# Two-block transformer kernel: the second block's mixer input projections from full-precision to three single-pass products of rounded parts

## The chip, the cores and the metric

The kernel runs on one core of one Trainium2 chip. The metric is the device time of one execution in microseconds. A core has TensorE (PE, with weight loads shown apart as PEld), VectorE (DVE), ScalarE (ACT), GpSimd (POOL) and SyncE (SP), which issues the DMAs of this kernel. Each engine works through its own list of instructions in order, and waits on semaphores written by hand.

## The reference, cut to what matters

The program computes two blocks on 256 tokens of width 1024, all in fp32. The first has three attention branches and a mixture of 32 experts. The second has two layers, and the change lies in their mixers:

```python
def even_mixer(x, w_in, w_out, rel_bias):
    h = x @ w_in
    q_r, k_r, v_r, g_r, q_d, k_d, v_d = jnp.split(h, list(EVEN_SPLITS), axis=-1)
    ...
def odd_mixer(x, w_in, gate_b, conv_w, w_out):
    h = x @ w_in
    qk, v, o, gates = jnp.split(h, list(ODD_SPLITS), axis=-1)
    qk = jax.nn.silu(causal_dwconv(qk, conv_w))
    ...
def second_block(x, ...):
    for layer in range(2):
        mix = even_mixer(...) if layer % 2 == 0 else odd_mixer(...)
        x = layer_norm(DEEPNORM_ALPHA * x + mix, ...)
        x = layer_norm(DEEPNORM_ALPHA * x + conv_ffn(x, ...), ...)
```

The input projections `x @ w_in` have 3584 columns in the even mixer and 4104 in the odd one.

## The kernel before, in words

**Weights.** The second block's weights come as panels of 1024 x 512 (2 MB), each into one of four ring buffers (`ring`, 4096 columns of 128 partitions, part of the tensor `lower`). SyncE issues the load of a panel when the last job that reads the panel four before it is done (`load_panel`, L931 issues it). In the trace all of the ring, the constants, the residual rows and the statistics are named `lower`, everything else `upper`.

**Jobs.** The order of a mixer's work is a list, `jobs`, written out by hand. A job is some products on PE (`run_job`) into one of the PSUM banks and its emptying by ACT or DVE (`empty_job` on each). All three engines walk the same list. PE signals `job_done`, and the emptying engine `job_empty`. PE starts job n after job n-2 is emptied in the even mixer, and after job n-4 in the odd mixer.

The jobs that the change touches are these:
- `b_feature` (16 in the even mixer) and `conv` (16 in the odd one): 128 output features for 256 tokens, 8 products with 128x128 of weights against `xT` (128x256), L1643.
- `b_token` (6 in the even mixer, 8 in the odd one): 128 tokens by 512 features, 8 products with 128x128 of `xT` against a weight row of 512, L1648.

An fp32 product is shown as two records of a weight load and a matmul, so a job has 16 records on PE.

**Even mixer.** Four `xt` jobs turn the normalized rows into `xT` (PE L1639; ACT empties at L1157, DVE at L2447). Then come eight features (q and k of the dilated attention) and two tokens (its v). After them, eight steps interleave the rest with the dilated attention: in each step PE has the scores of one unit, two to three jobs and the turn and value products of earlier units. The jobs are eight features (q and k of the retention) each followed by a `swap` job (PE L1652, DVE L2457 to L2459), two tokens (v), and the retention's scores and values. DVE has the row maximum and the normalization of a unit, ACT its exponentials (L1063). The two last tokens (g) end the projections.

**Odd mixer.** After the first feed-forward comes the same `xt` (ACT L1159, DVE L2449), then four tokens (v), between them the gates, and four `row_spread` jobs (PE L1694, DVE L2489, L2490). The exponentials of the gates follow (DVE L2517 to L2520, ACT L1105, L1106). Sixteen `conv` jobs follow. DVE makes each one's convolution from PSUM (L2469 once, L2471 three times), ACT its tanh (L1110), and DVE finishes it one conv later (L2343, `finish_conv`). From the ninth conv on the mLSTM units lie between them (scores L1700 and DVE L2497, turns L1706, values L1711). Four tokens (o), mixed with the last units, end the projections.

**What ACT does for a conv**, from `empty_job`:

```python
                if jb["kind"] == "conv":
                    o_ = jb["order"]
                    empty(act, n)
                    act.activation(conv_t[:, o_ % 2, :], conv_acc[:, o_ % 2, :], ACT.Tanh, scale=0.5).then_inc(conv_tanh, 1)
```

**Feed-forward.** It already works with rounded parts, in the type fp32r. ACT rounds 128x1024 of weights (L1340, L1345), DVE subtracts to get the remainder (L2878, L2883), and PE adds three products, high x high, high x low and low x high (L2175 with 128x256, L2188 with 128x512).

**Around it.** GpSimd copies expert weights while the experts run (L1003). After the last expert DVE adds the experts' sums to the residual (L2759, L2763) and normalizes (L2773), and six filler products keep PE busy (L1465).

## Time and profile before

| | |
|---|---|
| median of 3 runs | 2134.96 us (2131.45 to 2135.23) |
| profiled execution, span from first to last instruction | 2132.1 us |
| mean granted TensorE clock | 0.954 of full speed |
| PE busy | 1919.8 us |
| DVE busy | 766.9 us |
| ACT busy | 459.3 us |
| second block, from the first even projection to the end | 1382.9 to 2132.1 us |

No time is given for the profiled execution beside its span. The span is 2.9 us under the median and inside the three runs' range, so that both count as one level. The table's busy times are of the whole program. What an engine can still take up is read stage by stage. A busy row in a grouped list gives the time in which the group's engine had any of its instructions under way, and the mean duration of one is longer than its share, since neighbours overlap.

### The profile page before, as it was taken

What the parts mean: (1) busy time and instruction counts of PE and PEld (TensorE: products, weight loads), DVE (VectorE), ACT (ScalarE), POOL (GpSimd) and SP (SyncE); (2) the same over time, 40 slices, a digit from 0 to 9 for tenths busy, and PEclk for the clock granted to TensorE, in tenths of its full rate; (3) what the DMA queues carried; (4) which work ended last, traced back from release to release, by engine and by line L of the source; (5) the groups of instructions that cost most, each with busy time, mean ns of one, the idle gap of its engine ahead of it and who ended that gap; (6) DMA issues with size and microseconds to landing.
All of it is one profiled execution on the core that took longest, in us unless ns stands there. A gap on an engine that the chain in (4) does not pass through costs nothing.

```text
span 2132.1 us, 29136 instructions
## 1 busy us (share of the span) xinstructions
PE 1919.8 (90%) x10850; PEld 1100.1 (52%) x10851; DVE 766.9 (36%) x1509; ACT 459.3 (22%) x905; POOL 222.6 (10%) x124
## 2 busy tenths in 40 slices
PE   6999998987899878876877799999999999999997
PEld 3767766521233222211222222376489976748997
DVE  2223232422131221222122222314367754536776
ACT  1222231200011000000000000212344541124553
POOL 0000000012212222222222122000000000000000
PEclk9999998979999989988999999999999999999999
DMA  9344583699999999999999999943176646433662
GB/s 355 109 158 156 204 258 100 238 398 424 424 425 372 424 426 428 425 425 425 425 427 425 426 418 408 409 159 109 31 207 181 187 134 158 160 87 108 188 177 89
DMA packets 189167, 590.97 MB, mean 277 GB/s; under 512 B 10579, under 2 KB 110738, under 8 KB 153140
## 3 DMA queue, kind: packets, MB, share of 16 engines
q1 hardware_dynamic: 187084, 587.69, 72.5%
q10 hardware_dynamic: 2024, 2.46, 0.4%
q8 instruction: 42, 0.69, 0.1%
q14 instruction: 17, 0.14, 0.0%
HBM read 589.05 MB, written 2.63 MB: 278 GB/s over the span
## 4 chain that ended last, share of the span: by engine, by line
PE 66%; DMA 29%; DVE 2%; ACT 1%; issue 1%; SPq 0%; ACTq 0%; DVEq 0%
DMA lower<-in_exp_w 27%; PE psum L2175 11%; PE psum L1530 8%; PE psum L1911 6%; PE psum L2188 5%; PE psum L1643 5%; PE psum L1648 5%; PE psum L1920 4%; PE psum L1955 3%; PE psum L1675 3%; PE psum L1612 2%; PE psum L1618 1%; PE psum L1538 1%; DMA lower<-in_mod_w 1%; PE psum L1994 1%
## 5 line engine op out<-in xcount | busy, mean ns | idle before, releaser
L1003 POOL COPY upper<-upper 128x2048 f32<-128x2048 f32 x120 | 222.4, 1893 | 1101.7 <-PE psum L1974 770.9
L1920 PE MATMUL psum<-lower,upper 128*32 128x512 f32 x1280 | 189.8, 715 | 105.8 <-DMA lower<-in_exp_w 100.4
L2175 PEld LDWEIGHTS psum<-rounded 128*128 128x128 f32 x2112 | 257.4, 188 | 3.6
L2175 PE MATMUL psum<-rounded 128*128 128x256 f32 x2112 | 258.8, 282 | 0.0
L1911 PE MATMUL psum<-lower,upper 128*64 128x512 f32 x896 | 212.8, 623 | 33.0 <-DMA lower<-in_exp_w 33.0
L2680 DVE TENSOR_SCALAR upper<-psum 128x512 f32<-128x512 f32 (+1 forms) x34 | 23.0, 677 | 592.4 <-PE psum L1920 360.4
L1530 PE MATMUL psum<-upper,lower 128*128 128x256 f32 (+1 forms) x880 | 165.7, 388 | 4.1 <-ACT upper L1049 4.1
L1920 PEld LDWEIGHTS psum<-lower,upper 128*32 128x32 f32 x1280 | 36.4, 120 | 251.3 <-issue 126.6
L1911 PEld LDWEIGHTS psum<-lower,upper 128*64 128x64 f32 x896 | 62.1, 140 | 181.6 <-issue 125.1
L1530 PEld LDWEIGHTS psum<-upper,lower 128*128 128x128 f32 (+1 forms) x880 | 130.3, 173 | 35.4 <-issue 10.8
L1271 ACT ACTIVATE upper<-upper 128x512 f32<-128x512 f32 x32 | 20.2, 632 | 545.2 <-DVE upper L2680 545.2
L2188 PE MATMUL psum<-rounded 128*128 128x512 f32 x528 | 130.6, 396 | 3.0 <-DVE rounded L2919 3.0
L1643 PE MATMUL psum<-upper,lower 128*128 128x256 f32 x512 | 115.4, 385 | 1.5 <-DVE upper L2447 1.5
L2878 DVE TENSOR_TENSOR rounded<-lower,rounded 128x1024 fp32r<-128x1024 f32 x88 | 107.1, 1222 | 7.9 <-ACT rounded L1340 5.4
L2188 PEld LDWEIGHTS psum<-rounded 128*128 128x128 f32 x528 | 96.6, 189 | 23.8 <-DVE rounded L2919 4.1
L1643 PEld LDWEIGHTS psum<-upper,lower 128*128 128x128 f32 x512 | 97.5, 192 | 17.0 <-issue 2.3
L1955 PE MATMUL psum<-upper 128*64 128x512 f32 x448 | 100.5, 597 | 2.5 <-ACT upper L1276 2.5
L1648 PE MATMUL psum<-lower,upper 128*128 128x512 f32 x224 | 100.8, 603 | 0.7 <-DVE upper L2449 0.7
L1340 ACT ACTIVATE rounded<-lower 128x1024 fp32r<-128x1024 f32 x88 | 91.4, 1046 | 4.5 <-PE psum L1718 3.3
L1974 PE MATMUL psum<-upper 128*32 128x512 f32 x640 | 74.1, 596 | 4.1 <-ACT upper L1276 4.1
L2650 DVE TENSOR_TENSOR upper<-lower,upper 128x64 f32<-128x64 f32 x66 | 69.9, 1100 | 0.0
L1648 PEld LDWEIGHTS psum<-lower,upper 128*128 128x128 f32 x224 | 42.4, 192 | 50.7 <-issue 49.2
(408 smaller groups left out, 2008.4 us busy)
## 6 DMA issues: line engine op xcount, KB each, us to landing
lower<-in_exp_w SPq DMA_DIRECT2D x128, 2048.0 KB, 24.9
upper<-in_exp_w SPq DMA_DIRECT2D x128, 1024.0 KB, 20.2
lower<-in_ffn_w_up SPq DMA_DIRECT2D x88, 512.0 KB, 5.3
lower<-in_mod_w SPq DMA_DIRECT2D x12, 2048.0 KB, 10.4
lower<-in_w_in SPq DMA_DIRECT2D x12, 2048.0 KB, 9.5
lower<-in_ffn_w_down SPq DMA_DIRECT2D x44, 512.0 KB, 5.7
lower<-in_odd_w_in SPq DMA_DIRECT2D x8, 2048.0 KB, 11.7
lower<-in_even_w_in SPq DMA_DIRECT2D x7, 2048.0 KB, 13.3
```

Source lines behind the costliest of these rows:

```text
L1003: pool.tensor_copy(w2_pair[j], w2_ahead[j]).then_inc(w2_in[2 * j], 16)
L1340: act.activation(rounded(up_parts[b][0][:, at]), ring[ffn_panels[layer][b] % 4][:, at], ACT.Copy).then_inc(up_hi_ready, 1)
L1530: ins = pe.matmul(o[m * half:m * half + m, 0:T], w[:, k, start:start + m], hT[:, k, :], start=(k == 0), stop=(k == KD - 1), tile_position= ...
L1643: ins = pe.matmul(o[:, 0:T], w[:, k, jb["start"]:jb["start"] + P], xT[:, k, :], start=(k == 0), stop=(k == KD - 1))
L1648: ins = pe.matmul(o[:, :], xT[:, k, P * jb["tile"]:P * jb["tile"] + P], w[:, k, :], start=(k == 0), stop=(k == KD - 1))
L1911: ins = pe.matmul(bank[first_bank + r % 2][64 * half:64 * half + 64].rearrange("p (g n) -> p g n", g=2), rows, gate_and_up(k, r), start=Fa ...
L1920: ins = pe.matmul(o[32 * r:32 * r + 32].rearrange("p (g n) -> p g n", g=2), rows[:, 0:FEW], gate_and_up(k, r), start=first, stop=last, til ...
L1955: ins = pe.matmul(o[64 * half:64 * half + 64], rows[:, k % 4, 64 * (k // 4):64 * (k // 4) + 64], w2[k][:, 512 * half:512 * half + 512], st ...
L1974: ins = pe.matmul(o[at:at + 32], rows[:, part, 32 * r:32 * r + 32], w2[2 * r + part][:, 512 * half:512 * half + 512], start=(r == 0), stop ...
L2175: ins = pe.matmul(bank[4 + b][:, T * g:T * g + T].rearrange("p (i n) -> p i n", i=NT), w[:, g, k, :], x[:, k], start=(k == m == 0), stop=( ...
L2188: ins = pe.matmul(bank[2 * i + half], h[:, P * i:P * i + P], w[:, 512 * half:512 * half + 512], start=False, stop=True, skip_group_check=True)
L2878: return dve.tensor_tensor(rounded(up_parts[b][1][:, at]), ring[ffn_panels[layer][b] % 4][:, at], rounded(up_parts[b][0][:, at]).bitcast(F ...
```

## The change

- The two projections' weights are split into 60 **units** of 128x1024 (28 even, 32 odd). A feature or conv job has one unit, a token panel has four (two of the eight k-chunks each), shared by the panel's two token jobs.
- For each unit, ACT rounds the weights to fp32r into one of four places (`w_hi`; the first three units are rounded by GpSimd), and DVE subtracts the rounded part from the panel in place (`w_lo`). PE waits for `w_lo_ready` of the job's unit.
- `units_before` sets where these stand: before the emptying of the job two places ahead of the unit's first job, or of the last job that uses the unit four before, whichever is later. Each is in the in-order list of its engine.
- `xT` is split as well: ACT rounds four 128x512 parts after each `xt` (`mixer_hi`), and DVE subtracts (`mixer_lo`).
- PE then has 24 single products per job in place of 16 records. The first feature of the even mixer has them in two groups, so that it can start before the low part of `xT` is there.
- To have semaphores for this, several tables' semaphores are merged. To have fp32r tensors over the ring and the rows, the one `lower` tensor becomes `tables`, `rows`, `ring0` to `ring3`.

```diff
+        w_places = {
+            "even": [arena.view(at_mod + 2048, 1024), arena.view(moe_end, 1024), arena.view(at_mod + 3072, 1024), g2b],
+            "odd": [arena.view(x_at, 1024), arena.view(x_at + 1024, 1024), arena.view(odd_end, 1024),
+                    arena.view(odd_end + 1024, 1024)]}
...
+                for part in (range(4) if token_ else [jb["start"] // P]):
+                    if (q, part) not in unit_of:
+                        unit_of[q, part] = len(w_units)
+                        w_units.append(dict(panel=q, part=part, token=token_, first=n, place=w_places[kind][(len(w_units) - start) % 4],
+                                            before=len(w_units) - 4 if len(w_units) >= start + 4 else None))
+                    w_units[unit_of[q, part]]["last"] = n
+                    jb["split"].append(unit_of[q, part])
+            for u in range(start + 4, len(w_units)):
+                w = w_units[u]
+                units_before.setdefault(max(w["first"] - 2, w_units[u - 4]["last"]), []).append(u)
...
+            before = w_units[u]["before"]
+            if before is not None:
+                if before in part_ends:
+                    eng.wait_ge(w_part_used, part_ends[before])
+                else:
+                    eng.wait_ge(job_done, w_units[before]["last"] + 1)
...
+            for u in range(even_unit0, even_unit0 + 3):
+                unit_loaded(pool, u)
+                pool.tensor_copy(rounded(unit_hi(u)), unit_source(u)).then_inc(w_hi_ready, 1)
...
+            def w_hi(u):
+
+                unit_loaded(act, u)
+                place_free(act, u)
+                act.activation(rounded(unit_hi(u)), unit_source(u), ACT.Copy).then_inc(w_hi_ready, 1)
+
             def empty_job(n):
                 jb = jobs[n]
+                for u in units_before.get(n, ()):
+                    w_hi(u)
...
+            def mixer_hi(kind, turned_jobs):
+
+                for n in turned_jobs:
+                    empty_job(n)
+                    if n == job_xt0[0]:
+                        act.wait_ge(z_normed, 4)
+                    empty(act, n)
+                    i, half = jobs[n]["tile"], jobs[n]["half"]
+                    act.activation(rounded(x_part(x_hi_of(kind), i, half)), x_part(xT, i, half),
+                                   ACT.Copy).then_inc(x_hi_ready, 1)
...
                     for b in range(2):
                     ffn_chunk(layer, b, base + NF - 2 + b, 11 * layer + 11, more=False, next_down=b == 0)
+                    if layer == 0:
+                        for u in range(odd_unit0 + 2 * b, odd_unit0 + 2 * b + 2):
+                            w_hi(u)
...
                 elif kind in ("b_feature", "conv"):
+                    [u] = jb["split"]
+                    pe.wait_ge(w_lo_ready, u + 1)
...
+                    products = [((w_h, x_hi), (w_l, x_hi)), ((w_h, x_lo),)]
+                    if n != n_jobs + 4:
+                        products = [products[0] + products[1]]
...
+                        w_h, w_l = unit_hi(u)[:, k % 2, :], unit_source(u)[:, k % 2, :]
+                        for m, (x, w) in enumerate(((x_hi, w_h), (x_hi, w_l), (x_lo, w_h))):
+                            ins = pe.matmul(o[:, :], rounded(x[:, k, i, :]), rounded(w), start=(k == m == 0),
+                                            stop=(k == KD - 1 and m == 2))
+                        if i == NT - 1 and k in (1, 3, 5):
+                            ins.then_inc(w_part_used, 1)
...
+            def w_lo(u):
+
+                dve.wait_ge(w_hi_ready, u + 1)
+                dve.tensor_tensor(rounded(unit_source(u)), unit_source(u), rounded(unit_hi(u)).bitcast(F32),
+                                  ALU.subtract).then_inc(w_lo_ready, 1)
...
+            for u in range(even_unit0, even_unit0 + 3):
+                w_lo(u)
             products = ((gate_part, up_part), (gate_tanh, hidden))
             for i in range(NT):
                 dve.wait_ge(spread_done, N_EXP + 1 + i)
```

**Place 1, the odd mixer's conv jobs, ACT and DVE.** On ACT before, the exponentials of the gates (L1105, L1106), then the tanh of twelve convs in a row (L1110; L1167 empties a turn):

```order
L1105 ACTIVATE upper<-upper 128x256
L1106 ACTIVATE upper<-upper 128x8
L1110 ACTIVATE upper<-upper 128x256 [waits job_emptied_by_dve] x12
L1167 ACTIVATE upper<-psum 128x128 [waits job_done]
L1110 ACTIVATE upper<-upper 128x256 [waits job_emptied_by_dve] x2
```

ACT with the change (L1174 is `w_hi`, L1191 and L1192 are the exponentials, L1196 is the tanh):

```order
L1191 ACTIVATE upper<-upper 128x256
L1192 ACTIVATE upper<-upper 128x8
L1174 ACTIVATE rounded_upper<-ring 128x1024 [waits mixer_w_part_used,panel_slot3_in]
L1196 ACTIVATE upper<-upper 128x256 [waits job_emptied_by_dve]
L1174 ACTIVATE rounded_upper<-ring 128x1024 [waits job_done,panel_slot3_in]
L1196 ACTIVATE upper<-upper 128x256 [waits job_emptied_by_dve]
L1174 ACTIVATE rounded_rows<-ring 128x1024 [waits job_done,panel_slot0_in]
L1196 ACTIVATE upper<-upper 128x256 [waits job_emptied_by_dve]
```

DVE before, from the last row spread to the second conv (L2469 and L2471 are the convolution):

```order
L2490 TENSOR_TENSOR upper<-psum,upper 128x256
L2517 TENSOR_REDUCE upper<-upper 128x4 [waits job_emptied_by_dve]
...
L2520 TENSOR_TENSOR upper<-upper 128x8 [waits dve_own]
L2469 TENSOR_SCALAR upper<-psum,lower 128x256 [waits job_done]
L2471 SCALAR_TENSOR_TENSOR upper<-psum,lower,upper 128x255 [waits dve_own]
...
L2469 TENSOR_SCALAR upper<-psum,lower 128x256 [waits job_done]
```

DVE with the change, from the third row spread to the second conv (L2480 is `w_lo`, L2611 and L2613 are the convolution, L2466 is `finish_conv`):

```order
L2480 TENSOR_TENSOR rounded_ring_0<-ring,rounded_rows 128x8x128 [waits mixer_w_hi]
L2631 TENSOR_TENSOR upper<-psum,upper 128x128 [waits job_done]
L2632 TENSOR_TENSOR upper<-psum,upper 128x256
L2659 TENSOR_REDUCE upper<-upper 128x4 [waits job_emptied_by_dve]
...
L2480 TENSOR_TENSOR rounded_ring_0<-ring,rounded_upper 128x8x128 [waits mixer_w_hi]
L2611 TENSOR_SCALAR upper<-psum,tables 128x256 [waits job_done]
L2613 SCALAR_TENSOR_TENSOR upper<-psum,tables,upper 128x255 [waits dve_own]
...
L2466 SCALAR_TENSOR_TENSOR upper<-upper 128x256 [waits conv_tanh]
L2480 TENSOR_TENSOR rounded_ring_0<-ring,rounded_rows 128x8x128 [waits mixer_w_hi]
L2611 TENSOR_SCALAR upper<-psum,tables 128x256 [waits conv_done,job_done]
```

What moved: a rounding stands between every two tanhs on ACT, and a subtraction, which waits for that rounding, between every two convolutions on DVE.

**Place 2, the end of the experts, DVE and GpSimd.** DVE before, from the last expert's copy to the sums with the residual:

```order
L2730 COPY upper<-psum 128x2 [waits spread_ready,slot_info_done]
L2693 COPY upper<-psum 128x512 [waits gathered_turned]
...
L2759 TENSOR_TENSOR upper<-psum,lower 128x512 [waits spread_done]
L2759 TENSOR_TENSOR upper<-psum,lower 128x512
L2763 TENSOR_TENSOR lower<-lower,upper 128x512 [waits dve_own]
```

DVE with the change (L2903 and L2907 are those sums):

```order
L2872 COPY upper<-psum 128x2 [waits spread_ready,slot_info_done]
L2835 COPY upper<-psum 128x512 [waits gathered_turned]
...
L2480 TENSOR_TENSOR rounded_ring_0<-ring,rounded_upper 128x8x128 [waits mixer_w_hi] x3
L2903 TENSOR_TENSOR upper<-psum,rows 128x512 [waits spread_done]
L2903 TENSOR_TENSOR upper<-psum,rows 128x512
L2907 TENSOR_TENSOR rows<-rows,upper 128x512 [waits dve_own]
```

What moved: three subtractions stand ahead of the sums; what they wait for is one row that GpSimd has new at the end of its list, a rounding of three units (`CAST`, 128x1024, waits for the first even panel).

## Rows read from the trace of the kernel before

**Rows 1.** The page, busy time, share of the span, instructions: PE.

```profile
PE 1919.8 (90%) x10850; PEld 1100.1 (52%) x10851; DVE 766.9 (36%) x1509; ACT 459.3 (22%) x905; POOL 222.6 (10%) x124
```

**Rows 2.** The page, costliest groups: count | busy us, mean ns | idle before, releaser.

```profile
L2175 PE MATMUL psum<-rounded 128*128 128x256 f32 x2112 | 258.8, 282 | 0.0
...
L1643 PE MATMUL psum<-upper,lower 128*128 128x256 f32 x512 | 115.4, 385 | 1.5 <-DVE upper L2447 1.5
L2878 DVE TENSOR_TENSOR rounded<-lower,rounded 128x1024 fp32r<-128x1024 f32 x88 | 107.1, 1222 | 7.9 <-ACT rounded L1340 5.4
...
L1340 ACT ACTIVATE rounded<-lower 128x1024 fp32r<-128x1024 f32 x88 | 91.4, 1046 | 4.5 <-PE psum L1718 3.3
```

**Rows 3.** Timeline of PE in the first feed-forward: start us, us, what.

```profile
1645.67 5.89 PE L2175 MATMUL psum<-rounded 128*128 128x256 f32 x48
1651.39 2.97 PE L2188 MATMUL psum<-rounded 128*128 128x512 f32 x12
1654.20 5.88 PE L2175 MATMUL psum<-rounded 128*128 128x256 f32 x48
```

**Rows 4.** Timeline of one conv job of the odd mixer, DVE and ACT.

```profile
1797.02 0.48 DVE L2469 TENSOR_SCALAR upper<-psum,lower 128x256 f32<-128x256 f32 x1 [1.08 <-PE psum L1643]
1797.54 1.52 DVE L2471 SCALAR_TENSOR_TENSOR upper<-psum,lower,upper 128x255 f32<-128x255 f32 x3
1798.97 0.41 DVE L2343 SCALAR_TENSOR_TENSOR upper<-upper 128x256 f32<-128x256 f32 x1
1799.09 0.42 ACT L1110 ACTIVATE upper<-upper 128x256 f32<-128x256 f32 x1 [3.04 <-DVE upper L2471]
1800.47 0.48 DVE L2469 TENSOR_SCALAR upper<-psum,lower 128x256 f32<-128x256 f32 x1 [1.08 <-PE psum L1643]
```

**Rows 5.** End of the experts: first even panel's issue and landing, GpSimd's copies, DVE's sums.

```profile
L931 SPq DMA_DIRECT2D lower<-in_even_w_in x1: 402/402/402, 1358.8 to 1358.8; - x1
DMA to landing us min/median/max: 13.3/13.3/13.3
...
L1003 POOL COPY upper<-upper 128x2048 f32<-128x2048 f32 x120 | 222.4, 1893 | 1101.7 <-PE psum L1974 770.9
1373.11 1.29 DVE L2759 TENSOR_TENSOR upper<-psum,lower 128x512 f32<-128x512 f32 x2 [8.53 <-PE psum L2138]
```

**Rows 6.** Start of the even projections: timeline; then one stretch with PE, PEclk among its columns.

```profile
1382.92 29.55 PE L1643 MATMUL psum<-upper,lower 128*128 128x256 f32 x128 [1.46 <-DVE upper L2447]
...
1384.00:1385.00 1.00, 1.00 (x3) 0.50 1.03 381
```

**Rows 7.** Timeline of PE in the even mixer's steps: first, third feature; last v token.

```profile
1427.55 7.17 PE L1643 MATMUL psum<-upper,lower 128*128 128x256 f32 x32
...
1435.72 3.72 PE L1643 MATMUL psum<-upper,lower 128*128 128x256 f32 x16
...
1472.92 7.05 PE L1648 MATMUL psum<-lower,upper 128*128 128x512 f32 x16
```

**Rows 8.** Timeline, odd mixer: row spreads, gates' exponentials, first conv's last three instructions.

```profile
1784.43 1.99 PE L1694 MATMUL psum<-upper 4*128 4x256 f32 x8
...
1789.66 2.87 ACT L1105 ACTIVATE upper<-upper 128x128 f32<-128x128 f32 x8 [10.34 <-DVE upper L2520]
...
1790.63 1.52 DVE L2471 SCALAR_TENSOR_TENSOR upper<-psum,lower,upper 128x255 f32<-128x255 f32 x3
```

**Rows 9.** Timeline, odd mixer: ninth conv, sixteenth conv's last three instructions, first o token.

```profile
1817.74 0.48 DVE L2469 TENSOR_SCALAR upper<-psum,lower 128x256 f32<-128x256 f32 x1 [0.51 <-PE psum L1643]
...
1845.88 1.52 DVE L2471 SCALAR_TENSOR_TENSOR upper<-psum,lower,upper 128x255 f32<-128x255 f32 x3
...
1846.08 7.05 PE L1648 MATMUL psum<-lower,upper 128*128 128x512 f32 x16
```

**Rows 10.** Stretches of even steps and convs: us, busy (x) by engine, PEclk, DMA, GB/s.

```profile
1440.00:1460.00 20.00, 19.96 (x106) 16.15 (x107) 9.32 (x27) 5.21 (x17) 0.00 (x0) 1.00 0.30 106
...
1793.00:1817.00 24.00, 24.00 (x113) 21.13 (x112) 16.03 (x36) 2.92 (x7) 0.00 (x0) 1.00 0.46 113
```

187 lines of the change are left out of this document (130 added, 57 removed).

## The prediction

> **What bounds the kernel now.** I read the page's busy times first. PE has work in 90% of the span, DVE in 36%, ACT in 22% [rows 1], so fewer PE cycles should help. But that is an average over stages. I therefore looked at each mixer's stretch. In the even mixer's steps PE is busy 19.96 of 20 us, DVE 9.32, ACT 5.21. In seven conv jobs of the odd mixer PE is busy 24 of 24 us, and DVE already 16.03 [rows 10]. One conv job takes 3.45 us from start to start on DVE (1797.02 to 1800.47), and DVE waits 1.08 us of them for PE [rows 4]. So PE sets the pace in both, and the room under it is small where DVE has the convolutions: 1.08 us per job.
>
> **What a job costs PE.** The feed-forward has the new kind of product. 48 products of 128x256 take 1651.39 - 1645.67 = 5.72 us, 0.119 each; 12 of 128x512 take 2.81 us, 0.234 each [rows 3]. A feature or conv is then 24 x 0.119 = 2.86 us in place of 3.45, and a token 24 x 0.234 = 5.6 in place of 6.9 (7.05 less some 0.15 in which the last product's tail lies under the next job) [rows 4, 7]. With 32 features and convs at 0.59 and 14 tokens at 1.28, PE has 18.9 + 17.9 = 36.8 us less to do. That is the most the change can give.
>
> **What is added.** 57 roundings on ACT of 1.046 us and 60 subtractions on DVE of 1.222 [rows 2], 60 and 73 us. In a row a subtraction costs 1.15, since it overlaps its neighbour by some 0.08 (an estimate from how L2471 and L2343 overlap [rows 4]). The place of each in its engine's list decides what it costs.
>
> *End of the experts.* Three subtractions stand ahead of DVE's sums and wait for GpSimd, which waits for the first even panel. It is issued at 1358.8 and lands 13.3 later, at 1372.1 [rows 5]. No row shows a rounding on GpSimd. The nearest is its copy of 128x2048 at 1.893 us [rows 5]: half of it, 0.95, is one end, and the whole, 1.89, the other. I take 0.95, the same work by element: GpSimd is done at 1375.0 and the third subtraction at 1376.2, where the sums began at 1373.11. That is +3.1 us, all on the path, for PE has only fillers there. With 1.89 it is +5.9. Below +2 it can't be, since three subtractions alone take 3.5 us from the landing. The Trainium skill (GPSIMD Engine Reference, Key points) says that GpSimd shares its SBUF interfaces with VectorE and contends with its instructions that have two SBUF inputs. The second and third rounding run beside such subtractions, so by it this term would lie toward +5.9. No row here shows it.
>
> *Start of the even projections.* PE starts at 1382.92, after the last `xt` emptying [rows 6]. Now ACT must also round a 128x512 part before it can empty its second `xt`, and then round that: some 1.2 us (between 0.6, one such rounding, and 2.5, four of them; a rounding of 512 is about half of 1.046 plus its start). PE's clock is at half there (0.50 at 1384) [rows 6], and stays so for as long as before: no term.
>
> *Even features and v tokens of the dilated attention.* ACT has 1.05 + 0.4 per 2.86 us of PE and DVE 1.2: hidden. -(8 x 0.59 + 2 x 1.28) = -7.3.
>
> *Even steps and g tokens.* Here 9.8 us could be saved (8 features, 4 tokens). I take 1.0. In a step with two features each `swap` on DVE waits for ACT's emptying, each rounding stands behind an emptying or behind the exponentials, and each subtraction stands in front of the next swap. PE has 2.86 us per feature to cover emptying, rounding and subtraction, 0.4 + 1.09 + 1.15 = 2.6, and beside them DVE's 9.3 us per 20 [rows 10], with no slack left. Following the listing from the first feature, the third would start 7.1 us after it, before 8.2 (1435.72 - 1427.55) [rows 7]. By the last v token the gain is used up, since four roundings stand in front of the emptying for which that panel's first token waits. The four for the g panel do the same. Ends: -6 and +4.
>
> *Odd start.* Two subtractions stand behind the last feed-forward chunk, in front of the layer norm, and the parts of `xT` are rounded and subtracted before the first token: +1.1 and +0.8 (together 0.5 to 3). Four tokens: -5.1.
>
> *First conv.* On DVE two subtractions (2.3) stand between the row spreads, so that ACT's exponentials start at 1792.0 in place of 1789.66. They take 2.87, and only then comes the third conv's rounding, 1.09, its subtraction, 1.14, and then DVE's first convolution, 2.05. It ends at 1799.1. Before, it ended at 1790.63 + 1.52 = 1792.15 [rows 8]: +7.0 (+3.5, if ACT had the rounding ready, to +8).
>
> *Convs 2 to 9: a ring.* ACT rounds for conv n+3 right behind the tanh of conv n, and DVE subtracts for n+3 right in front of the convolution of n+1. So after the last L2471 of conv n come: tanh, 0.03 + 0.33 to ACT's next instruction; rounding 1.05 + 0.04; subtraction 1.14; convolution 2.05 (1797.02 to 1799.09) [rows 2, 4]. That is 4.64 us per conv in place of 3.45, whatever PE does. `finish_conv` (0.41) fits into DVE's wait. Eight steps at 1.19: +9.5. If the ring did not close, DVE alone would take 2.4 + 1.15 = 3.6 per conv: +1.
>
> *Convs 10 to 16.* Before, 1819.8 (2.05 after 1817.74) to 1847.4 (1845.88 + 1.52), 27.6 us [rows 9]. Six of seven still have a subtraction in the ring: 6 x 1.19 = 7.1. The last unit's subtraction stands so late that PE's 2.86 us also lie in the ring: about +1. Together +8, with ends +2 (DVE's throughput alone) and +13 (scores and turns fully in the ring too).
>
> *o tokens.* The first needs four new subtractions: 2.6 us after the last convolution the first is there, then four quarters of a token at 1.4 each, 8.2 in all. Before, the token ended at 1846.08 + 6.9, 5.6 after 1847.4 [rows 9]: +2.6. The other three save 3.8, and the second panel's first rounding and subtraction cost 1.4 (0 to 2.5) between short PE jobs.
>
> **Sum.** Even: 3.1 + 1.2 - 7.3 - 1.0 = -4.0. Odd: 1.9 - 5.1 + 7.0 + 9.5 + 8.0 + 2.6 - 3.8 + 1.4 = +21.5. Together +17.5 us. On the profiled span, 2132.1, that is 2149.6. On the median, 2134.96, it is **2152.5 us**. DMAs, merged semaphores and the new tensor borders cost nothing: the panels are asked for by the same jobs, four panels ahead, and the first takes 13.3 us to land [rows 5], less than the 23 us that two panels' jobs take even at 2.86 each. If the clock or a panel is late in the conv stretch, the ring's wait on PE hides up to 1.8 us per conv.
>
> A change under 0.2% (4.3 us) can't be told from none in a measurement of this kernel.
>
> **Rivals.**
> - *PE's saving comes through* (VectorE and ScalarE run ahead of it, so that PE sets the pace). -36.8 + 3.1 + 1.2: **2102.5**. It decides if the new work takes less than 2.86 us per conv. For it: idle ACT, 2.92 of 24 us busy [rows 10]. Against: DVE alone needs 3.6.
> - *No ring, DVE's throughput alone*: first conv +3.5, convs +1 and +2, o tokens 1 less. Odd sum +3.0, even -4.0: **2134**, and with a better even mixer 2129. It decides if ACT's rounding is done before DVE gets there. The listing speaks against it, since tanh and rounding alternate on ACT.
> - *PE's clock falls in the ring's gaps.* PE would be busy 2.86 of 4.64 us, and a job at half clock takes 24 x 0.238 = 5.7, which is over 4.64. For all sixteen this is +17: **2170**. For it: the clock was at 0.50 after gaps of 1.5 us around the `xt` jobs [rows 6]. Against: at 5.7 us a job PE is busy throughout, which should raise it again, and PE has two to three jobs of slack before DVE misses one. The Trainium skill (TensorE: Matmul & The Clock Gate, What's actually happening) calls the throttled state the default, which activity releases. The row agrees: the slow stretch ends with PE busy.
> - *The products are not single passes*: excluded by 0.119 us each [rows 3].
>
> **How the numbers follow.** The ring 0.74, its own range 2143 to 2163 from the ends above. DVE's throughput 0.12, PE's saving 0.05, the clock 0.09. The range of 2131 to 2166 leaves out the second case, the lower half of the throughput case and the tail of the clock case. Faster by over 0.2% (under 2130.7): 0.05 + 0.05 = 0.10. Within it: 0.05 + 0.02 = 0.07. Slower: 0.83.
>
> **What would show it.** Right: in the conv jobs DVE's first instruction waits for nothing of PE; the subtraction waits for ACT; start to start is 4.6 us; PE is idle 1.8 of them, waiting for the subtraction. The sums after the experts start some 3 us later. Feature jobs at the even start take 2.86 us. Wrong: conv jobs under 4 us (the ring is not closed); an even mixer that gains or loses over 5 us against -4.0; a granted clock under 0.9 in the conv stretch; a first conv that ends under 5 us later relative to the row spreads.

## The result, and the profile after

The changed kernel takes **2158.1 us** (median of 4 runs, 2154.4 to 2160.7), the kernel before 2135.1 beside it: 1.012 of before, 95% interval 1.010 to 1.014. Run a second time beside other kernels it took 2159.0 against 2130.25, 1.0131 (1.0115 to 1.0147). By the ratios it is 26 and 28 us slower, by the medians 23 and 29. The prediction was 2152.5 with a range of 2131 to 2166, and "slower" at 0.83: right in sign and range, 5.6 us low.

The head of the page after. PE is busy for 19 us less than in [rows 1], and the span is 27 us longer; DVE and ACT have gained 76 and 59 us:

```profile
span 2158.9 us, 30068 instructions
PE 1900.7 (88%) x11218; PEld 1131.1 (52%) x11219; DVE 842.9 (39%) x1577; ACT 518.2 (24%) x970; POOL 226.6 (10%) x127
```

One thing has to be known before two spans are compared. The end of the experts, whose code is the same in all kernels here, lies elsewhere in each execution: their last product on PE (`64x512`, eight in a row) starts at 1371.95 in the profile before, at 1368.37 after, and between 1365.90 and 1372.95 in the thirteen profiles. I therefore compare stretches between landmarks, each read from PE's or DVE's timeline. The first landmark, before and after:

```profile
1371.95 1.99 PE L2138 MATMUL psum<-upper 64*128 64x512 f32 x8 [0.79 <-ACT upper L1303]
1368.37 1.99 PE L2261 MATMUL psum<-upper 64*128 64x512 f32 x8 [0.79 <-ACT upper L1389]
```

"After, again" is the second profile of the same change, from run e11 below.

| stretch, us | before | after | after, again |
|---|---|---|---|
| last product of the experts to first even feature | 10.97 | 18.16 | 18.17 |
| to first `v_d` token (8 features) | 29.39 | 25.49 | 25.68 |
| to first feature of the steps (2 tokens) | 15.24 | 12.53 | 12.53 |
| to first `v_r` token (steps) | 36.31 | 39.18 | 39.18 |
| to the first feed-forward | 89.78 | 87.71 | 87.70 |
| **even mixer** | **181.7** | **183.1** | **183.3** |
| first feed-forward to DVE's 1st conv | 236.47 | 243.72 | 244.04 |
| 1st to 9th conv | 27.63 | 35.05 | 35.07 |
| 9th to 16th conv | 27.62 | 39.40 | 39.37 |
| 16th conv to the second feed-forward | 86.82 | 89.35 | 89.31 |
| **odd mixer, with the feed-forward ahead of it** | **378.5** | **407.5** | **407.8** |

The even mixer costs 1.4 us, the odd one 29.0. Both columns of after agree within 0.4 us in every row. One row is not fixed by the order of the work alone: the first. Eight profiles (after, e11, e1 to e5, e10) have the same work at the start of the even mixer, e5 but for fillers. In five of them GpSimd's first rounding starts 0.20 to 0.24 us behind the experts' last product, and the row has 17.8 to 18.2 us. In three (e2, e3, e10) the first panel landed earlier, the rounding starts 1.45 to 1.92 us ahead of that product, and the row has 15.6 to 16.1, the even sum 180.7 to 181.0.

**The ring.** DVE's timeline after, two convs (start, us, then line, operation, tiles, shapes, and idle time before with what ended it). It answers to [rows 4]:

```profile
1799.77 0.48 DVE L2611 TENSOR_SCALAR upper<-psum,tables 128x256 f32<-128x256 f32 x1
1800.28 1.52 DVE L2613 SCALAR_TENSOR_TENSOR upper<-psum,tables,upper 128x255 f32<-128x255 f32 x3
1801.71 0.41 DVE L2466 SCALAR_TENSOR_TENSOR upper<-upper 128x256 f32<-128x256 f32 x1
1803.23 1.22 DVE L2480 TENSOR_TENSOR rounded_ring<-ring,rounded_rows 128x1024 fp32r<-128x1024 f32 x1 [1.10 <-ACT rounded_rows L1174]
1804.37 0.48 DVE L2611 TENSOR_SCALAR upper<-psum,tables 128x256 f32<-128x256 f32 x1
```

ACT's and PE's of the same conv:

```profile
1801.83 0.42 ACT L1196 ACTIVATE upper<-upper 128x256 f32<-128x256 f32 x1 [3.24 <-DVE upper L2613]
1802.15 1.04 ACT L1174 ACTIVATE rounded_rows<-ring 128x1024 fp32r<-128x1024 f32 x1
...
1799.99 0.36 PE L1755 MATMUL psum<-rounded_upper 128*128 128x256 f32 x1 [1.50 <-DVE rounded_ring L2480]
```

Conv (L2611, L2613), tanh (L1196), rounding (L1174), subtraction (L2480), next conv: 1804.37 - 1799.77 = 4.60 us, where it was 3.45. ACT idles 3.24 us, DVE 1.10, PE 1.50: DVE waits for ACT's rounding, ACT for DVE's convolution, PE for DVE's subtraction. No engine is busy throughout, and yet the loop of ACT and DVE sets the pace.

**The head of the even mixer**, GpSimd and DVE after, beside [rows 5]:

```profile
1368.57 4.00 POOL L1081 CAST rounded_upper<-ring 128x1024 fp32r<-128x1024 f32 x3 [47.52 <-DMA ring<-in_even_w_in]
...
1369.64 5.13 DVE L2480 TENSOR_TENSOR rounded_ring<-ring,rounded_upper 128x1024 fp32r<-128x1024 f32 x3 [8.64 <-POOL rounded_upper L1081]
1374.70 1.28 DVE L2903 TENSOR_TENSOR upper<-psum,rows 128x512 f32<-128x512 f32 x2
```

The sums (L2903) begin 6.33 us after the experts' last product, before 1.16. The durations of the three subtractions are in the row of that line (ns, least, median, most):

```profile
L2480 DVE TENSOR_TENSOR rounded_ring<-ring,rounded_upper x3: 1212/2024/2051, 1369.6 to 1373.6; 128x1024 fp32r<-128x1024 f32 x3
```

**The even steps.** PE's four long waits between the first feature of the steps and the last token, and what ACT did ahead of the third of them (four roundings, then the emptying, L1253):

```profile
1438.06 0.36 PE L1755 MATMUL psum<-rounded_rows 128*128 128x256 f32 x1 [2.84 <-DVE rounded_ring L2480]
...
1452.40 0.35 PE L1755 MATMUL psum<-rounded_rows,rounded_upper 128*128 128x256 f32 x1 [1.74 <-DVE rounded_ring L2480]
...
1463.73 0.78 PE L1769 MATMUL psum<-rounded_upper,rounded_rows 128*128 128x512 f32 x1 [3.06 <-ACT upper L1253]
...
1492.60 0.50 PE L1769 MATMUL psum<-rounded_upper,rounded_rows 128*128 128x512 f32 x1 [1.64 <-ACT upper L1253]
```

```profile
1459.53 2.94 ACT L1174 ACTIVATE rounded_upper<-ring 128x1024 fp32r<-128x1024 f32 x3
1462.37 1.04 ACT L1174 ACTIVATE rounded_rows<-ring 128x1024 fp32r<-128x1024 f32 x1
1463.31 0.36 ACT L1253 ACTIVATE upper<-psum 128x256 f32<-128x256 f32 x1
```

**The clock.** Stretches of the profile after (length; then PE, PEld, DVE, ACT, POOL busy; granted clock, DMA share, GB/s), first after:

```profile
1380.00:1392.00 12.00, 9.15 (x41) 8.78 (x42) 6.91 (x19) 5.80 (x16) 0.00 (x0) 0.50 0.79 256
1800.00:1828.00 28.00, 18.64 (x144) 17.55 (x144) 21.28 (x40) 7.91 (x13) 0.00 (x0) 1.00 0.51 129
1828.00:1836.00 8.00, 5.56 (x26) 5.59 (x27) 5.63 (x13) 2.06 (x3) 0.00 (x0) 0.57 0.28 79
1862.00:1880.00 18.00, 12.27 (x42) 10.65 (x43) 10.07 (x18) 5.01 (x7) 0.00 (x0) 0.63 0.48 175
```

and the last two of before:

```profile
1828.00:1836.00 8.00, 8.00 (x41) 7.07 (x40) 5.65 (x17) 1.00 (x3) 0.00 (x0) 1.00 0.69 251
1862.00:1880.00 18.00, 18.00 (x58) 9.69 (x57) 4.00 (x19) 1.71 (x5) 0.00 (x0) 1.00 0.29 85
```

0.50 is the lower level, 1.2 GHz. In the ring itself PE is busy 18.64 of 28 us and keeps 2.4 GHz. Half clock stands behind the longer gaps: 4.91 us ahead of the transposes, 4.31 ahead of the first scores (1826 to 1830), 3.58 and 3.67 around the 16th conv. It also stands at places without such a gap (1750 to 1753, 1760 to 1767, 1784 to 1791), and these differ between executions of the same code: the second profile of the change has 1.00 in the first and the third of them, and 0.57 from 1794 to 1798, in the second conv. Added up over windows of 2 us it lasts 17 us between 1366 and 1556 (before 3), and 48 us between 1736 and 1966 (before 14; 41 in the second profile of the change). In all that is 65 us against 17 before. It accounts for most of why PE's busy time fell by 19 us and not by the 36.8 of the prediction: in the three stretches with half clock above PE is busy some 70% of the time, and 48 us more at half speed are then some 17 us of busy time (an estimate).

### The profile page after: what moved, and what is told of

Same layout as the page of the kernel before. It is cut to its first block, busy times and chain, and to the rows that moved or that the text cites. A ratio compares the mean times of both kernels' runs of the same rounds, so it can differ in the third digit from the quotient of the medians.

```text
span 2158.9 us, 30068 instructions
## 1 busy us (share of the span) xinstructions
PE 1900.7 (88%) x11218; PEld 1131.1 (52%) x11219; DVE 842.9 (39%) x1577; ACT 518.2 (24%) x970; POOL 226.6 (10%) x127
## 4 chain that ended last, share of the span: by engine, by line
PE 60%; DMA 27%; DVE 5%; issue 4%; ACT 3%; SPq 0%; ACTq 0%; POOL 0%; POOLq 0%; DVEq 0%
DMA ring<-in_exp_w 25%; PE psum L2298 11%; PE psum L1632 8%; PE psum L2311 5%; PE psum L2034 5%; PE psum L1769 4%; PE psum L2043 4%; PE psum L1755 3%; PE psum L1798 3%; PE psum L2078 2%; PE psum L1714 2%; PE psum L1720 1%; PE psum L1640 1%; DMA ring<-in_mod_w 1%; PE psum L2117 1%
## 5 line engine op out<-in xcount | busy, mean ns | idle before, releaser
L2043 PE MATMUL psum<-ring,upper 128*32 128x512 f32 x1280 | 194.1, 729 | 104.5 <-DMA ring<-in_exp_w 99.4
L2298 PEld LDWEIGHTS psum<-rounded_upper 128*128 128x128 f32 x2112 | 257.4, 188 | 3.6
L2298 PE MATMUL psum<-rounded_upper 128*128 128x256 f32 x2112 | 258.8, 282 | 0.0
L2034 PE MATMUL psum<-ring,upper 128*64 128x512 f32 x896 | 210.2, 618 | 32.8 <-DMA ring<-in_exp_w 32.8
L1632 PE MATMUL psum<-upper,ring 128*128 128x256 f32 (+1 forms) x880 | 167.8, 393 | 3.0 <-ACT upper L1127 3.0
L1632 PEld LDWEIGHTS psum<-upper,ring 128*128 128x128 f32 (+1 forms) x880 | 130.2, 175 | 36.2 <-issue 11.5
L2311 PE MATMUL psum<-rounded_upper 128*128 128x512 f32 x528 | 130.6, 396 | 3.8 <-DVE rounded_upper L3062 3.8
L3021 DVE TENSOR_TENSOR rounded_upper<-ring,rounded_upper 128x1024 fp32r<-128x1024 f32 x88 | 107.1, 1222 | 8.6 <-ACT rounded_upper L1426 6.2
L2311 PEld LDWEIGHTS psum<-rounded_upper 128*128 128x128 f32 x528 | 96.6, 189 | 24.5 <-DVE rounded_upper L3062 4.9
L1426 ACT ACTIVATE rounded_upper<-ring 128x1024 fp32r<-128x1024 f32 x88 | 91.5, 1046 | 5.3 <-PE psum L1841 3.3
L2792 DVE TENSOR_TENSOR upper<-tables,upper 128x64 f32<-128x64 f32 x66 | 69.9, 1100 | 0.0
L1755 PE MATMUL psum<-rounded_upper 128*128 128x256 f32 x224 | 53.8, 299 | 12.0 <-DVE rounded_ring L2480 12.0
L2078 PEld LDWEIGHTS psum<-upper 128*64 128x64 f32 x448 | 30.4, 137 | 64.0 <-issue 59.2
```

Of the source, the lines that this page charges most:

```text
L1426: act.activation(rounded(up_parts[b][0][:, at]), ring[ffn_panels[layer][b] % 4][:, at], ACT.Copy).then_inc(up_hi_ready, 1)
L1632: ins = pe.matmul(o[m * half:m * half + m, 0:T], w[:, k, start:start + m], hT[:, k, :], start=(k == 0), stop=(k == KD - 1), tile_position= ...
L1755: ins = pe.matmul(sums, rounded(w[:, k, :]), rounded(x[:, k]), start=(g == k == m == 0), stop=(g == len(products) - 1 and k == KD - 1 and ...
L2034: ins = pe.matmul(bank[first_bank + r % 2][64 * half:64 * half + 64].rearrange("p (g n) -> p g n", g=2), rows, gate_and_up(k, r), start=Fa ...
L2043: ins = pe.matmul(o[32 * r:32 * r + 32].rearrange("p (g n) -> p g n", g=2), rows[:, 0:FEW], gate_and_up(k, r), start=first, stop=last, til ...
L2078: ins = pe.matmul(o[64 * half:64 * half + 64], rows[:, k % 4, 64 * (k // 4):64 * (k // 4) + 64], w2[k][:, 512 * half:512 * half + 512], st ...
```

## Experiments

Each is an edit of the changed kernel. "Even" and "odd" are the two sums of the table above, in the run's own profile; ratios are to the kernel before.

| run | ratio (95%) | even | odd |
|---|---|---|---|
| e1 convs fp32 | 1.0000 (0.9991 to 1.0010) | 183.1 | 380.4 |
| e2 rounding a job earlier | 1.0043 (1.0029 to 1.0057) | 180.7 | 387.7 |
| e3 even mixer only | 1.0015 (1.0005 to 1.0026) | 181.0 | 376.8 |
| e4 GpSimd subtracts, odd | 1.0055 (1.0038 to 1.0071) | 183.3 | 390.6 |
| e5 five fillers more | 1.0132 (1.0111 to 1.0152) | 183.1 | 400.4 |
| e6 three features fp32 | 1.0114 (1.0089 to 1.0139) | 178.0 | 407.3 |
| e7 = e1 + e6 | 0.9982 (0.9967 to 0.9998) | 179.5 | 377.4 |
| e8 = e7, GpSimd rounds, even | 0.9939 (0.9925 to 0.9954) | 169.3 | 377.4 |
| e9 = e8, later, and odd | **0.9924** (0.9909 to 0.9938) | 168.3 | 374.0 |
| e10 fillers, odd | 1.0136 (1.0120 to 1.0152) | 180.7 | 404.6 |
| e11 the change again | 1.0131 (1.0115 to 1.0147) | 183.3 | 407.8 |

**e1: convs back in fp32.**

```diff
-                if jb["kind"] not in ("b_feature", "conv", "b_token"):
+                if jb["kind"] not in ("b_feature", "b_token"):
...
+                elif kind == "conv":
+                    w = ring[jb["panels"][0] % 4].rearrange("p (k n) -> p k n", k=KD)
+                    for k in range(KD):
+                        ins = pe.matmul(o[:, 0:T], w[:, k, jb["start"]:jb["start"] + P], xT[:, k, :],
+                                        start=(k == 0), stop=(k == KD - 1))
```

> Only the odd mixer's 16 conv jobs go back to the old product (fp32, 3.45 us, from xT and the unchanged panel); its tokens and the whole even mixer stay split. Theory (ring of ACT and DVE in the conv stretch, 4.60 us per conv in the profile after): start to start of the convs falls back to 3.45 us, PE has no gap there, and the stretch from the last row spread to the 16th convolution loses its +26 us. What is left is the even mixer (+1.4 us between the two profiles) and the odd start and o tokens (about 0 to +3): 2135 to 2140 us. Rival (the loss sits in the token jobs and in PE's clock at the start of the mixers): the convs give back under 10 us, 2148 or more.

Measured 2131.1, before 2130.3, 4 us under the range that I had. The convs are at 27.62 and 27.63 us again, and the odd stretch loses 27.1 of its 29.0 us. The rival is out: the loss sits in the convs' split.

**e2: only the order on ACT.** Each conv's rounding is issued one job earlier, in front of a tanh instead of behind it. The work is the same.

```diff
                 units_before.setdefault(max(w["first"] - 2, w_units[u - 4]["last"]), []).append(u)
+                early = 3 if jobs[w["first"]]["kind"] == "conv" else 2
+                hi_before.setdefault(max(w["first"] - early, w_units[u - 4]["last"]), []).append(u)
...
-                for u in units_before.get(n, ()):
+                for u in hi_before.get(n, ()):
                     w_hi(u)
```

> ACT issues each conv's rounding one job earlier, in front of the tanh behind which it stood; nothing else moves, DVE does the same work. Theory (ring): the rounding is ready when DVE has finished a convolution, the 1.10 us in which DVE waits for ACT goes, and a conv takes DVE's own 2.41 + 1.15 = 3.6 us instead of 4.60. Seven steps before the ninth conv and some five after it: 10 to 12 us less than after, 2146 to 2148 us. Rival (DVE or PE is bound by the amount of work, not by the order): 4.60 us per conv stays, 2158. Rival (PE's clock falls in the gaps and sets the pace): also 2158, with a granted clock under 0.9 between the first and the ninth conv.

Measured 2140.5 (1.0043), 17 to 19 us less than the change, where I had expected 10 to 12. The convs give what I expected (1st to 9th 27.25 instead of 35.05, 9th to 16th 34.74 instead of 39.40). In its profile the stretch ahead of the first conv (239.9 instead of 243.7) and the one behind the 16th (85.7 instead of 89.4) are shorter as well, which I had not counted. DVE's timeline of this run has no wait any more:

```profile
1800.89 0.48 DVE L2614 TENSOR_SCALAR upper<-psum,tables 128x256 f32<-128x256 f32 x1
1801.41 1.52 DVE L2616 SCALAR_TENSOR_TENSOR upper<-psum,tables,upper 128x255 f32<-128x255 f32 x3
1802.84 0.42 DVE L2469 SCALAR_TENSOR_TENSOR upper<-upper 128x256 f32<-128x256 f32 x1
1803.18 1.22 DVE L2483 TENSOR_TENSOR rounded_ring<-ring,rounded_rows 128x1024 fp32r<-128x1024 f32 x1
1804.31 0.47 DVE L2614 TENSOR_SCALAR upper<-psum,tables 128x256 f32<-128x256 f32 x1
```

One conv takes 3.42 us, DVE's own work (I had 3.6; consecutive instructions overlap by some 0.09). This shows the ring: one instruction moved past another on ACT gave 1.18 us per conv. It also shows the ceiling: at 3.42 DVE is as slow as PE was at 3.45, so on DVE the split of the convs can't win. The stretch from the 9th to the 16th conv stays long (34.74, before 27.62).

**e3: even mixer only.** No odd units, odd tokens and convs in fp32.

```diff
-        odd_unit0 = split_units("odd", even_all_end, len(jobs))
+        odd_unit0 = len(w_units)
```

> Only the even mixer is changed; the odd mixer is as before, its unit roundings and subtractions are gone from the end of the first feed-forward too. The two traces say that the even mixer costs +1.4 us from the end of the experts to the first feed-forward: 2136 to 2138 us, and the odd mixer has the rest, about 22 to 29 us. The prediction said -4.0 for it: 2131. A third way: the experts ended 3.6 us earlier in the profile after; if that comes from the change and not from one execution, the time is 2133.

Measured 2132.9 against 2130.3, 3.2 us by the ratio (1 to 5.5), where I had expected 2136 to 2138: the even mixer gains nothing. Its profile has 181.0 us, 2 less than after. The head explains that: here GpSimd's first rounding starts at 1365.96, 1.45 us ahead of the experts' last product (1367.41), after 0.20 us behind it. The panel landed earlier against it, and the first feature came 16.11 us after that product instead of 18.16.

**e4: GpSimd subtracts for the odd mixer**, on top of e2.

```diff
+            for u in range(odd_unit0 + 4, len(w_units)):
+                pool.wait_ge(w_hi_ready, u + 1)
+                pool.tensor_tensor(rounded(unit_source(u)), unit_source(u), rounded(unit_hi(u)).bitcast(F32),
+                                   ALU.subtract).then_inc(w_lo_ready, 1)
...
                 for u in units_before.get(n, ()):
-                    w_lo(u)
+                    if u < odd_unit0:
+                        w_lo(u)
```

> As with the rounding one job earlier, and the odd mixer's subtractions from the fifth unit on run on GpSimd, which has nothing else to do there; DVE is left with its 2.41 us of convolution per conv. No row shows a subtraction on GpSimd; its rounding of 128x1024 took 1.33 us, its copy half of 1.893. If the subtraction takes under 2.86 us, PE sets the pace, 2.86 to 3.1 us per conv, less than the 3.45 of the kernel before: odd mixer about -9 against before, 2126 to 2130 us. If it takes 4 us, GpSimd sets the pace at 4.0 per conv and the time is some 2146. DVE's convolutions may also take longer while GpSimd works beside them: then their mean goes over the 0.48 us that one step takes now.

Measured 1.0055, slower than before, although GpSimd's subtractions took 2.0 to 2.6 us each, under 2.86. I had 2126 to 2130 for that case, and named longer instructions on DVE as what could spoil it. DVE's and GpSimd's timelines:

```profile
1798.83 2.10 DVE L2473 SCALAR_TENSOR_TENSOR upper<-upper 128x256 f32<-128x256 f32 x1
...
1802.99 0.41 DVE L2473 SCALAR_TENSOR_TENSOR upper<-upper 128x256 f32<-128x256 f32 x1
1803.51 0.48 DVE L2619 TENSOR_SCALAR upper<-psum,tables 128x256 f32<-128x256 f32 x1
1804.03 1.52 DVE L2621 SCALAR_TENSOR_TENSOR upper<-psum,tables,upper 128x255 f32<-128x255 f32 x3
1805.47 1.77 DVE L2473 SCALAR_TENSOR_TENSOR upper<-upper 128x256 f32<-128x256 f32 x1
...
1798.64 4.15 POOL L1087 TENSOR_TENSOR rounded_ring<-ring,rounded_upper 128x1024 fp32r<-128x1024 f32 x2
1804.55 2.40 POOL L1087 TENSOR_TENSOR rounded_ring<-ring,rounded_rows 128x1024 fp32r<-128x1024 f32 x1 [1.76 <-ACT rounded_rows L1181]
```

The last step of a conv (L2473, both inputs in SBUF) takes 0.41 us between GpSimd's instructions and 2.10 and 1.77 beside one; the steps that read PSUM (L2619, L2621) stay at 0.48 and 1.52. 1st to 9th conv: 28.10, and from the 16th to the feed-forward 91.3, with the o tokens behind GpSimd's subtractions too. The work taken from DVE came back as waiting inside another instruction. The Trainium skill (GPSIMD Engine Reference, Key points) says that GpSimd's SBUF interfaces are VectorE's, with contention for instructions with two SBUF inputs; the rows agree.

**e5: five fillers more** at the end of the experts. They are products that nobody reads.

```diff
-            keep_busy(bank[7], 6)
+            keep_busy(bank[7], 11)
```

> The changed kernel with 11 instead of 6 filler products at the end of the experts, so that PE is busy (with work that nobody reads) through the 4.91 us in which it waited for the normalized rows. Nothing else moves. Theory (part of the +7.2 us at the head of the even mixer is PE's clock): in the profile after the clock was 0.50 from the transposes at 1380.61 to 1392, the 16 transposes took 3.68 us and the first feature product 5.3. With the clock at full they take some 2.1 and 2.9: 3 to 4 us less, 2154 to 2155 where after had 2158 (1.0095 to 1.0105 of before), and the granted clock of the first feature is 1. Rival (it is only the wait for GpSimd and the subtractions): no change, or up to 0.5 us more.

Measured 1.0132: no gain. The half clock at the head lasted from some 1383.5 to 1387 instead of 1378 to 1392; the transposes were at 2.4 GHz, the first feature still not. The stretch to the first token did get shorter (42.19 instead of 43.65 us after the experts' last product), and at the first `v_r` token it was gone again (95.40, after 95.36). In between a feature took 4.60 us instead of 3.11, at half clock behind the same wait of 2.83 us for a subtraction. The clock of those 5 us, in this run and in the change again (which keeps 1.00 from 1420 to 1460):

```profile
1434.00:1439.00 5.00, 4.77 (x28) 4.64 (x28) 3.00 (x8) 0.17 (x2) 0.00 (x0) 0.66 0.00 0
```

```profile
1434.00:1439.00 5.00, 2.18 (x17) 1.80 (x16) 2.86 (x6) 3.25 (x7) 0.00 (x0) 1.00 0.00 0
```

So in this profile the half clock is shorter at the first gap and new at a later one. Whether the fillers moved it is not shown, for its places differ between executions anyway. The odd stretch of this one profile is 7 us shorter with the same code, and has 20 us of half clock between 1736 and 1966 where the two profiles of the change have 48 and 41. The profiled execution was the fastest of the four (2151.2; the others 2155.6 to 2160.0), and I don't credit that to the edit.

**e6: the first three even features in fp32**, so nothing stands ahead of the sums; the four emptyings of `xT` go ahead of its roundings.

```diff
-                if jb["kind"] not in ("b_feature", "conv", "b_token"):
+                if n < n_jobs + 7 or jb["kind"] not in ("b_feature", "conv", "b_token"):
...
-            for u in range(even_unit0, even_unit0 + 3):
-                unit_loaded(pool, u)
-                pool.tensor_copy(rounded(unit_hi(u)), unit_source(u)).then_inc(w_hi_ready, 1)
...
-            for u in range(even_unit0, even_unit0 + 3):
-                w_lo(u)
```

> The changed kernel, but the first three even features use the old product, so that no rounding or subtraction stands ahead of the sums after the experts, and the parts of xT are rounded behind all four emptyings. Theory (the head costs +7.2 us, 5.2 of it the three subtractions behind GpSimd, 1.2 the roundings between the emptyings, and clock): the head returns to before's, the three features cost 3 x 0.59 more: 5 us less than after, 2153 (1.009 of before). PE's clock recovers as before, within 1.3 us of the first feature. Rival (PE has slack there, or the later roundings only move): under 2 us.

The first feature comes 10.97 us after the experts' last product, exactly as before, and the even stretch is 178.0 (5.1 less than after). The ratio, 1.0114, can't tell that from 1.012 by itself. **e7** is the same with the convs in fp32, so that its partner is e1:

> Both: convs and the first three even features on the old product, everything else split as in the change. If the parts add up, it is the kernel with convs in fp32 (1.000 of before) less the 5 us of the head: 2125 to 2127 us, 0.998 of before, 4 to 5 us faster than before. If the head's gain is taken up by the even steps (which would then wait for their roundings longer), 1.000.

Measured 2127.5 against 2130.1, 0.9982 (0.9967 to 0.9998), where e1 had 1.0000 (0.9991 to 1.0010). The difference, some 4 us, is what the sum of the parts was expected to give (4 to 5), but the two intervals overlap slightly, so that its size is loose.

**e8: GpSimd rounds for the even mixer**, on top of e7, as far ahead as places are free.

```diff
+            pool.wait_ge(moe_out_ready, 3)
+            for n, us in sorted(units_before.items()):
+                for u in us:
+                    if u < odd_unit0:
+                        unit_loaded(pool, u)
+                        place_free(pool, u)
+                        if u in (11, 23):
+                            pool.wait_ge(job_done, n)
+                        pool.tensor_copy(rounded(unit_hi(u)), unit_source(u)).then_inc(w_hi_ready, 1)
```

> The kernel of the run above, and GpSimd does the even mixer's 25 roundings, as far ahead as places are free, so that ACT's emptyings stand behind none. In the even steps PE waited 2.84 and 1.74 us for subtractions and 3.06 and 1.65 for an emptying of ACT that stood behind four roundings: some 5 us to be had, 0.9955 of before. Against it: beside GpSimd's roundings the subtractions on DVE took 2.02 and 2.05 us at the head of the even mixer, 1.21 alone, and a DVE instruction with both inputs in SBUF took 2.10 instead of 0.42 beside GpSimd's subtraction. If each of 25 roundings costs DVE 0.8 us, that is up to 20 us of DVE's time, and where DVE is on the path the run is no faster than the one above, or up to 5 us slower.

Measured 0.9939; the even stretch falls from 179.5 to 169.3. From the first feature of the steps to the feed-forward it is 11.3 us shorter than in e7, since ACT's emptyings no longer stand behind roundings. At the head it lost 2.5 us, though: there GpSimd worked beside DVE's scalings (two of 128x512 took 0.88 us in e9, where it doesn't):

```profile
1376.51 2.33 DVE L2941 TENSOR_SCALAR upper<-rows 128x512 f32<-128x512 f32 x2
...
1377.33 3.59 POOL L1088 CAST rounded_upper<-ring 128x1024 fp32r<-128x1024 f32 x3
```

**e9: later, and for the odd tokens too.**

```diff
-            pool.wait_ge(moe_out_ready, 3)
+            pool.wait_ge(x_lo_ready, 4)
...
+            for u in range(odd_unit0 + 4, len(w_units)):
+                unit_loaded(pool, u)
+                place_free(pool, u)
+                pool.tensor_copy(rounded(unit_hi(u)), unit_source(u)).then_inc(w_hi_ready, 1)
```

> The kernel in which GpSimd rounds for the even mixer and convs and the first three features are fp32, with two edits: GpSimd starts its first rounding only when the parts of xT are subtracted, and it also does the odd mixer's roundings from the second v panel on. In the run before, the first roundings stood beside DVE's normalization (a scaling of 128x512 took 1.1 to 1.9 us instead of some 0.5 each) and the first feature came 2.5 us later than with ACT rounding (13.44 against 10.98 after the last product of the experts); and the first o token waited 3.96 us, half of it for roundings. If contention at the head was the cause, the first feature returns to 11.0 (-2.5 us), and the o token comes 1.4 to 2 us earlier: about 4 us less, 0.992 of before, 2113. If roundings beside the convs block their last step on DVE, the o part gives some back: 0.994.

Measured **2112.7 us against 2130.25, 0.9924**: faster than both kernels. The first feature is back at 10.98 us (the steps take 1.5 of these 2.5 us back), and the odd stretch is 3.5 us shorter, all of it behind the 16th conv. The scalings that grew beside GpSimd are short again:

```profile
1372.57 0.88 DVE L2942 TENSOR_SCALAR upper<-rows 128x512 f32<-128x512 f32 x2
...
1380.47 2.03 DVE L2505 TENSOR_TENSOR rounded_ring<-ring,rounded_rows 128x1024 fp32r<-128x1024 f32 x1 [1.00 <-POOL rounded_rows L1088]
```

The second row is a subtraction that still runs beside a rounding, 2.03 us; here PE has three fp32 features to do meanwhile.

**e10: fillers in the odd mixer's gaps.** Work that nobody reads is added; the output is the same.

```diff
+                    if kind == "conv":
+                        keep_busy(o, 1)
...
+                    if n > even_all_end and i == 0:
+                        keep_busy(o, 2)
```

> The changed kernel with a filler product (0.9 us, nobody reads it) at the head of each conv job and two at the head of the first token of each odd panel, all inside PE's waits of 1.5 us and more. Work on ACT and DVE is as in the change. Theory (the odd mixer's loss is the ring, plus half clock after the long gaps: 48 us at 0.50 between 1736 and 1966 in the profile after, 14 in before): the ring's 4.60 us per conv stay, and the half clock between the 9th conv and the last o token shrinks: 3 to 8 us less than after, 1.008 to 1.011 of before. Rival (clock alone is the loss of the odd mixer): 20 us less, 1.002. Rival (fillers delay products that were ready): equal to after or slower.

The 1st to 9th conv take 35.07 us as before the edit; the ring had 2.4 GHz nearly throughout without the fillers too. 9th to 16th: 38.2 instead of 39.4; from there to the feed-forward 85.0 instead of 89.3, at a clock of 0.91 in 1862 to 1880 where it was 0.63. Ahead of the first conv 2.4 us are lost. Together 3 us in the trace, and nothing in the time (1.0136 against 1.0131 for the change beside it). The half clock between 1736 and 1966 is down to 20 us, but e5's profile has the same 20 us with the odd mixer untouched, so that not even this is surely the edit's. What filling the gaps gave, less what the fillers cost, is under what these runs can measure.

**e11: the change again.** Its stretches stand in the first table.

> The changed kernel itself once more, beside the other runs on the same chip. It should again take 1.012 of before; its trace shows which terms repeat. Head of the even mixer (from the last product of the experts to the first feature) 18.2 us and conv period 4.60 us if they come from the order of work; places of half clock may differ.

Both numbers came as expected (18.17 us; 1799.56 to 1804.17 is 4.61), the ratio too.

## Why the prediction was right, and where its steps were not

The forecast of 17.5 us was made of 12 terms; the same landmarks now give 30.4 in the two profiles, the ratios 26 and 28, the medians 23 and 29. (The spans differ by 26.8, since the experts ended 3.6 us earlier in the profile after.)

- **Ring, convs 2 to 9: +9.5, measured +7.4.** The step is right: 4.60 us per conv (I had 4.64), idle times as listed. What I missed is that no subtraction stands between the 7th and the 8th conv: L2611 starts at 1822.79 and again 2.47 us later, and the step after that takes 4.95. So there are seven steps with a subtraction, not eight: six of 4.60 us, one of 4.95, and one of 2.47 without.
- **First conv: +7.0, measured +6.9** (5.05 later on DVE, with row spreads that started 1.87 earlier).
- **Convs 10 to 16: +8, measured +11.8.** The failed step is "the last unit's subtraction stands so late that PE's 2.86 us also lie in the ring: about +1". The 15th conv starts at 1859.21, the 16th at 1869.61, 10.4 us later (before 4.8, 1840.55 to 1845.36): +5.6. Rows of DVE and PE after:

```profile
1862.68 1.23 DVE L2480 TENSOR_TENSOR rounded_ring<-ring,rounded_upper 128x1024 fp32r<-128x1024 f32 x1 [1.43 <-ACT rounded_upper L1174]
...
1869.61 0.48 DVE L2611 TENSOR_SCALAR upper<-psum,tables 128x256 f32<-128x256 f32 x1 [4.04 <-PE psum L1755]
...
1864.05 0.55 PE L1755 MATMUL psum<-rounded_upper 128*128 128x256 f32 x1 [3.58 <-DVE rounded_ring L2480]
```

  Tanh, rounding, subtraction and product stand in series, and the product runs at half clock behind a gap of 3.58 us, 5.5 instead of 2.86.
- **First o token: +2.6, measured +5.5.** It waits 3.67 us for its first subtraction and then runs at half clock (8.5 us where its neighbour takes 5.8). The others: -2.4, measured -2.3.
- **Odd start: +1.9, measured +2.6; its four tokens: -5.1, measured -2.3.** The first token took 7.3 us, with half clock from 1750 to 1753, the second 8.1 (1762 to 1767 at half; before, it took 8.8 for the same reason), the others 5.6. The second profile of the change has +4.5 and -3.9, with a first token of 5.7: only the sum of the two terms, +0.3 and +0.7, is firm, where I had -3.2.
- **End of the experts: +3.1, measured +5.2** (6.33 against 1.16 us, [rows 5] beside the row of L2903 above). Three steps of the sum failed. GpSimd's rounding alone takes 1.04 (I took 0.95). What comes last is the first rounding and three subtractions in a row, 1369.64 to 1374.70, and not three roundings and one subtraction; by my own prices that was 0.95 + 3.5, some 0.3 us more than I put down. And two of the subtractions take 2.02 and 2.05 instead of 1.22 beside GpSimd: +1.6. This is for a panel that lands as in the profile after; in e2, e3 and e10 the start of the even mixer is 2.1 to 2.6 us shorter. The rule of the Trainium skill that I had beside the sum (GPSIMD Engine Reference, Key points) gave the direction: the trace agrees.
- **Start of the even projections: +1.2, measured +2.0; first eight features: -4.7, measured -3.9.** The failed step is "PE's clock stays at half for as long as before: no term". It stood at half from some 1378 to 1392, before from some 1383 to 1386.5 [rows 6]. The gap ahead of the transposes had grown to 4.91 us; with it filled, in e5, they ran at 2.4 GHz.
- **`v_d` tokens: -2.6, measured -2.7. Steps and g tokens: -1.0, measured +0.8.** Of 9.8 us that could be saved none was (a rest of -0.6 us lies behind the o tokens). PE waits 2.84 and 1.74 us for subtractions and 3.06 and 1.64 for emptyings behind four roundings. e8 shows it: with the roundings on GpSimd the same stretch is 11.3 us shorter than in e7.

By its own test the even part was wrong: +1.4 against -4.0 is off by over 5 (in the profiles of e2, e3 and e10, whose panel landed earlier, it is -0.7 to -1.0, off by 3). Its failed terms are the head, from the experts' last product to the first feature (7.2 us, I had 4.3), the steps (0.8 lost where I had 1.0 saved) and the first features and `v_d` tokens (6.6 saved, I had 7.3). The ring was right in its marks from the 2nd to the 9th conv (DVE's subtraction waits for ACT, start to start 4.6, PE waits for the subtraction 1.5 rather than 1.8), and e1 and e2 show it as cause. Behind the 9th three convolutions wait for PE (0.48, 0.43 and 4.04 us), which the marks excluded. The rival of the clock was half right: not in the ring, where it stayed at 1.00 (in the second profile but for 1794 to 1798), but around the 9th and the 16th conv and at both starts; from 1795 to 1871 the mean was 0.91, and 0.89 in the second profile. The sum of the throughput rival is 0.5 us too high (its odd terms add to +2.5, not +3.0), which changes nothing.

What the clock costs in all is not shown: e5 and e10 took away some of the half clock in one profile each, and in the time nothing came of either. The runs allow an estimate. Within the 73 runs of the twelve kernels with the change or part of it, each taken about its own kernel's mean, 0.01 less of mean granted clock went with some 9 us more. The eight runs of the change have 0.944 to 0.949, those of the kernel before 0.951 to 0.960, on average 0.009 more: some 8 of the 23 to 29 us. That is what goes together, and not proof of a cause.

That 2158 fell so near to 2152.5 owes something to luck, since the terms miss by 13 us in the profiles, the one overestimate among the large ones (the ring, 2.1) offsets only a part, and the medians of the first comparison lie 7 us under the sum of the landmarks.

## What to carry to other kernels

Cheaper products free an engine only if what feeds them runs ahead of it. Before splitting weights, write down for each engine in which order the new instructions stand to the old ones, and look for a loop through two queues: here one rounding behind a tanh cost 1.2 us a conv, and moving it one place forward gave it back. Then compare the helper's total work per job with the old pace: with 3.42 us on DVE against 3.45 on PE there was nothing to win for the convs, and the best kernel (0.9924) splits only jobs whose helper has time, and gives the rounding to an engine that stands in nobody's queue.
